# Routing stage of a one-core decoder layer: block plan with one block per partition, group masks in one instruction

### Which function is being tuned?

```python
lg = (xt @ w_rg) + b_rg                       # 4 groups
grp = jnp.argmax(lg, axis=-1)
p_grp = jnp.take_along_axis(jax.nn.softmax(lg, axis=-1), grp[:, None], axis=-1)
le = ((xt @ w_re) + b_re).reshape(N, 4, 8)     # 8 experts in each group
le = jnp.take_along_axis(le, grp[:, None, None], axis=1)[:, 0]
top_p, top_i = lax.top_k(jax.nn.softmax(le, axis=-1), 2)
gate = p_grp * (top_p / jnp.sum(top_p, axis=-1, keepdims=True))
expert = grp[:, None] * 8 + top_i
# the 4096 (token, expert) pairs are sorted by expert, each expert's are padded
# to whole blocks; dest is the slot of a pair, block_expert the expert of a block
dest = pstart[e_sorted] + (jnp.arange(A) - start[e_sorted])
block_expert = jnp.minimum(jnp.searchsorted(pend, block_start, side='right'), 31)
yb = lax.map(lambda a: (silu(a[0] @ w1[a[1]]) * (a[0] @ w3[a[1]])) @ w2[a[1]], (xs, block_expert))
```

### What was edited?

The masks of the four groups are made by one instruction instead of four, in three places. The plan is computed with block p on partition p: `ends` is compared with the block's number and with the number before it, the two sums give the block's expert and that of the block before, and their difference is `fresh`. Four small TensorE products (with the identity, and with the strictly lower triangle `before` for the running count) turn these columns into rows of PSUM on partition 0. The rows are made into `plan` on partition 0 only, after the fourth one-hot operand of the loop, and the remainder by LOADED comes from a multiplication and a shift instead of compares and a sum. GpSimd makes one constant more (14 in place of 13 steps).

```diff
--- before.py
+++ after.py
@@ -1796,7 +1796,7 @@
...
 
-def route(nc, logits, slot_gate, slots, plan, w1, w3, w2, weights):
+def route(nc, ident, logits, slot_gate, slots, plan, w1, w3, w2, weights):
 
@@ -1832,21 +1832,23 @@
...
         ones = sb("ones", [P, P])
-        cmp = sb("cmp", [P, TABLE, N_EXP])
-        expert, fresh, runs = sb("expert", [P, TABLE, 1]), sb("fresh", [P, TABLE]), sb("runs", [P, TABLE])
-        zeros_b = sb("zeros_b", [P, TABLE])
+        block_of, first_block = sb("block_of", [P, 2]), sb("first_block", [P, 1])
+        passed = sb("passed", [P, 2, N_EXP])
+        expert, fresh, runs, quotient = sb("expert", [P, 2, 1]), sb("fresh", [P, 1]), sb("runs", [P, TABLE]), sb("quotient", [P, TABLE], I32)
         not_first = sb("not_first", [P, N_EXP, NT])
         both_r, before_r, ones_r = (sb(n, s, F32R) for n, s in (("both_r", [P, NT * N_EXP]), ("before_r", [P, P]), ("ones_r", [P, P])))
-        MULTIPLES = -(-(N_EXP + 2) // LOADED)
-        multiples, passed = sb("multiples", [P, MULTIPLES]), sb("passed", [P, TABLE, MULTIPLES])
+        SHIFT = 12
+        FACTOR = (1 << SHIFT) // LOADED + 1
+        assert all(r * FACTOR >> SHIFT == r // LOADED for r in range(N_EXP + 2))
         row_hot = [sb(f"row_hot{b}", [P, P]) for b in range(4)]
...
         ps_slot = ctx.enter_context(nc.psum_tensor("ro_ps_slot", [P, CH], F32))
+        ps_rows = ctx.enter_context(nc.psum_tensor("ro_ps_rows", [P, 4, P], F32))
         consts, chain, asked, counted, exped = sem("consts"), sem("chain"), sem("asked"), sem("counted"), sem("exped")
-        plan_set = sem("plan_set")
+        columns_set, rows_made, plan_set = sem("columns_set"), sem("rows_made"), sem("plan_set")
         hot, placed, rows_known, row_set = sem("hot"), sem("placed"), sem("rows_known"), sem("row_set")
...
@@ -1869,13 +1871,15 @@
...
             step(pool.iota(index_block[:, :, :], pattern=[[1, TABLE]], base=0, **kw))
-            step(pool.iota(multiples[:, :], pattern=[[LOADED, MULTIPLES]], base=LOADED, **kw))
             kw["channel_multiplier"] = 1
+            step(pool.iota(block_of[:, :], pattern=[[-1, 2]], base=0, **kw))
+            step(pool.memset(first_block[:, :], 0.0))
+            step(pool.affine_select(out=first_block[:, :], in_=first_block[:, :], compare_op=ALU.is_gt, fill=1.0, base=0,
+                                    pattern=[[0, 1]], channel_multiplier=1))
             step(pool.iota(marks[:, :, :, 0], pattern=[[S, TOP], [P, NT]], base=1, **kw))
...
             step(pool.memset(zeros32[:, :], 0.0))
-            step(pool.memset(zeros_b[:, :], 0.0))
             step(pool.memset(not_first[:, :, :], 1.0))
...
@@ -1918,8 +1922,8 @@
...
 
-            for g in range(N_GROUP):
-                step(dve.tensor_tensor(masked[:, :, g, :], lexp[:, :, g, :], g_one[:, :, g:g + 1].broadcast_to([P, NT, PER_GROUP]), ALU.mult))
+            grid = [P, NT, N_GROUP, PER_GROUP]
+            step(dve.tensor_tensor(masked[:, :, :, :], lexp, g_one[:, :, :, None].broadcast_to(grid), ALU.mult))
             step(dve.tensor_reduce(le[:, :, :], masked[:, :, :, :].rearrange("p t g e -> p t e g"), AX.X, ALU.add))
...
@@ -1934,11 +1938,10 @@
...
                     src = le_rest
-                for g in range(N_GROUP):
-                    step(dve.tensor_tensor(onehot[c][:, :, g * PER_GROUP:(g + 1) * PER_GROUP], one[c][:, :, :],
-                                           g_one[:, :, g:g + 1].broadcast_to([P, NT, PER_GROUP]), ALU.mult))
-
-            dve.wait_ge(consts, 13)
+                step(dve.tensor_tensor(onehot[c][:, :, :].rearrange("p t (g e) -> p t g e", g=N_GROUP), one[c][:, :, None, :].broadcast_to(grid),
+                                       g_one[:, :, :, None].broadcast_to(grid), ALU.mult))
+
+            dve.wait_ge(consts, 14)
             dve.tensor_copy(before_r[:, :], before[:, :]).then_inc(hot, 1)
...
@@ -1976,24 +1979,28 @@
...
 
-            step(dve.tensor_tensor(cmp[:, :, :], index_block[:, :, :].broadcast_to([P, TABLE, N_EXP]), ends[:, None, :].broadcast_to([P, TABLE, N_EXP]), ALU.is_ge))
-            step(dve.tensor_reduce(expert[:, :, :], cmp[:, :, :], AX.X, ALU.add))
+            for j in range(2):
+                step(dve.tensor_scalar(passed[:, j, :], ends[:, :], block_of[:, j:j + 1], None, ALU.is_le))
+            step(dve.tensor_reduce(expert[:, :, :], passed[:, :, :], AX.X, ALU.add))
             ex = expert[:, :, :].rearrange("p b a -> p (b a)")
             step(dve.tensor_scalar(ex, ex, float(N_EXP - 1), None, ALU.min))
-            step(dve.tensor_copy(plan[:, 0, :], ex))
-            step(dve.memset(fresh[:, 0:1], 1.0))
-            step(dve.tensor_tensor(fresh[:, 1:TABLE], ex[:, 1:TABLE], ex[:, 0:TABLE - 1], ALU.not_equal))
-            step(dve.tensor_tensor_scan(runs[:, :], fresh[:, :], zeros_b[:, :], 1.0, ALU.add, ALU.add))
-
-            step(dve.tensor_tensor(passed[:, :, :], runs[:, :, None].broadcast_to([P, TABLE, MULTIPLES]), multiples[:, None, :].broadcast_to([P, TABLE, MULTIPLES]), ALU.is_ge))
-            step(dve.tensor_reduce(expert[:, :, :], passed[:, :, :], AX.X, ALU.add))
-            step(dve.scalar_tensor_tensor(out=runs[:, :], in0=expert[:, :, :].rearrange("p b a -> p (b a)"), scalar=-float(LOADED), in1=runs[:, :], op0=ALU.mult, op1=ALU.add))
-            step(dve.tensor_copy(plan[:, 1, :], runs[:, :]))
-            step(dve.tensor_copy(plan[:, 2, :], fresh[:, :]))
-
-            step(dve.tensor_copy(plan[:, 3, :], ends[:, N_EXP - 1:N_EXP].broadcast_to([P, TABLE])))
-            step(dve.tensor_scalar(plan[:, 3, :], plan[:, 3, :], 1, None, ALU.add))
-            dve.tensor_scalar(plan[:, 3, :], plan[:, 3, :], 1, None, ALU.arith_shift_right).then_inc(plan_set, 1)
+            step(dve.tensor_tensor(fresh[:, :], ex[:, 0:1], ex[:, 1:2], ALU.not_equal))
+            dve.tensor_tensor(fresh[:, :], fresh[:, :], first_block[:, :], ALU.max).then_inc(columns_set, 1)
+
+            def set_plan():
+
+                dve.wait_ge(rows_made, 1)
+                row = lambda j: ps_rows[0:1, j, 0:TABLE]
+                step(dve.tensor_copy(plan[0:1, 0, :], row(0)))
+                step(dve.tensor_copy(plan[0:1, 2, :], row(1)))
+                step(dve.tensor_copy(runs[0:1, :], row(2)))
+                step(dve.tensor_scalar(quotient[0:1, :], row(2), float(FACTOR), None, ALU.mult))
+                step(dve.tensor_scalar(quotient[0:1, :], quotient[0:1, :], SHIFT, None, ALU.arith_shift_right))
+                step(dve.scalar_tensor_tensor(out=runs[0:1, :], in0=quotient[0:1, :], scalar=-float(LOADED), in1=runs[0:1, :], op0=ALU.mult, op1=ALU.add))
+                step(dve.tensor_copy(plan[0:1, 1, :], runs[0:1, :]))
+                step(dve.tensor_copy(plan[0:1, 3, 0:1], ends[0:1, N_EXP - 1:N_EXP]))
+                step(dve.tensor_scalar(plan[0:1, 3, 0:1], plan[0:1, 3, 0:1], 1, None, ALU.add))
+                dve.tensor_scalar(plan[0:1, 3, 0:1], plan[0:1, 3, 0:1], 1, None, ALU.arith_shift_right).then_inc(plan_set, 1)
 
...
@@ -2004,6 +2011,8 @@
...
                                          op0=ALU.is_equal, op1=ALU.mult).then_inc(hot, 1)
+                if q == 3:
+                    set_plan()
 
...
@@ -2018,6 +2027,11 @@
...
             nc.tensor.matmul(ps_total[:, :, :].rearrange("p t e -> p (t e)"), ones_r[:, :], flat, start=True, stop=True).then_inc(counted, 1)
+            pe.wait_ge(columns_set, 1)
+            nc.tensor.matmul(ps_rows[0:1, 0, :], expert[:, 0, :], ident[:, :], start=True, stop=True)
+            nc.tensor.matmul(ps_rows[0:1, 1, :], fresh[:, :], ident[:, :], start=True, stop=True)
+            nc.tensor.matmul(ps_rows[0:1, 2, :], fresh[:, :], ident[:, :], start=True, stop=False)
+            nc.tensor.matmul(ps_rows[0:1, 2, :], fresh[:, :], before[:, :], start=False, stop=True).then_inc(rows_made, 1)
             for q in range(TOP * NT):
...
@@ -2385,7 +2399,7 @@
...
                 project_out(nc, ones_col, weights["in"], x, w_out, g_ffn, w_rg, b_rg, w_re, b_re, ident, logits, scratch)
-                route(nc, logits, slot_gate, slots, plan, w1, w3, w2, weights)
+                route(nc, ident, logits, slot_gate, slots, plan, w1, w3, w2, weights)
             experts(nc, w1, w3, w2, weights, ident, slot_gate, slots, plan, scratch)
```

### What does the profiler show before the change?

How to read it: one execution, slowest core, us unless ns; L and a number is a source line. 1 busy time by engine, 2 the same in 40 slices (tenths; PEclk the granted TensorE clock), 3 DMA queues, 4 the chain that set the end, 5 groups by cost and what they waited for, 6 DMA issues and landing times. The chain is left out here.

```text
span 2926.2 us, 36955 instructions
## 1 busy us (share of the span) xinstructions
PE 2607.1 (89%) x11850; PEld 2081.8 (71%) x11850; DVE 1452.0 (50%) x1803; ACT 1034.6 (35%) x1370; POOL 978.5 (33%) x567
## 2 busy tenths in 40 slices
PE   7999998999999999588888887799989948999996
PEld 5877776888888888455555565588768837777774
DVE  5367754431000000246555554676443368888884
ACT  5222312121111111055555555200021117788884
POOL 2211111111121121056565566343242223344443
PEclk9999999999999999689898988899989969999998
DMA  6233321112222221423333330777554329888884
GB/s 184 75 104 101 104 76 47 45 42 72 68 77 70 68 79 61 94 53 73 73 73 73 73 73 19 242 213 216 136 197 169 138 108 372 293 279 261 289 269 100
DMA packets 245519, 377.38 MB, mean 129 GB/s; under 512 B 38064, under 2 KB 154800, under 8 KB 234160
## 3 DMA queue, kind: packets, MB, share of 16 engines
q1 hardware_dynamic: 231904, 334.40, 36.4%
q0 software_dynamic: 13536, 41.96, 5.6%
HBM read 315.21 MB, written 112.46 MB: 146 GB/s over the span
## 5 line engine op out<-in xcount | busy, mean ns | idle before, releaser
L358 PE MATMUL p_main<-hT_hi,p_w_hi 128*128 128x512 f32 x1504 | 607.2, 404 | 0.0
L358 PE MATMUL p_main<-hT_hi,p_w_lo 128*128 128x512 f32 x1504 | 586.7, 390 | 0.0
L358 PE MATMUL p_main<-hT_lo,p_w_hi 128*128 128x512 f32 x1504 | 586.2, 390 | 0.0
L1010 POOL TENSOR_TENSOR at_p_lo<-at_probs,at_p_hi 128x1024 fp32r<-128x1024 f32 (+1 forms) x160 | 348.6, 2192 | 266.4 <-ACT at_p_hi L1161 265.4
L98 POOL TENSOR_TENSOR p_w_hi<-p_w_raw,ones_col 128x1024 fp32r<-128x1024 f32 x49 | 94.2, 1923 | 919.4 <-PE p_main L358 857.3
L358 PEld LDWEIGHTS p_main<-hT_lo,p_w_hi 128*128 128x128 f32 x1504 | 282.8, 188 | 67.2 <-issue 10.5
L358 PEld LDWEIGHTS p_main<-hT_hi,p_w_hi 128*128 128x128 f32 x1504 | 282.8, 188 | 67.0 <-issue 10.7
L358 PEld LDWEIGHTS p_main<-hT_hi,p_w_lo 128*128 128x128 f32 x1504 | 282.6, 188 | 59.7
L1197 DVE TENSOR_REDUCE at_least<-at_a 128x1 f32<-128x512 f32 (+2 forms) x320 | 180.9, 600 | 175.3 <-PE at_a L1094 116.1
L1157 ACT ACTIVATE at_probs<-at_st 128x1024 f32<-128x1024 f32 (+1 forms) x160 | 150.4, 940 | 292.5 <-PE at_st L1118 144.9
L2296 DVE TENSOR_TENSOR ex_in_lo<-ex_raw_in,ex_in_hi 128x1024 fp32r<-128x1024 f32 x184 | 216.8, 1221 | 40.8 <-ACT ex_in_hi L2225 40.5
(11 more groups left out here) (288 smaller groups left out, 5056.9 us busy)
## 6 DMA issues: line engine op xcount, KB each, us to landing
ex_raw_in<-in_w_dram SPq DMA_DIRECT2D x92, 1024.0 KB
ex_raw_out<-in_w_dram SPq DMA_DIRECT2D x46, 1024.0 KB
p_w_raw<-in_w_in_dram SPq DMA_DIRECT2D x49, 512.0 KB, 4.4
branch_gates<-p_arena SPq DMA_DIRECT2D x96, 256.0 KB, 2.1
me_gate<-branch_gates SPq DMA_DIRECT2D x32, 768.0 KB, 7.1
me_w_raw<-in_w_branch_dram SPq DMA_DIRECT2D x16, 768.0 KB, 9.4
me_y_lo<-branch_out SPq DMA_DIRECT2D x12, 1024.0 KB, 10.3
p_arena<-in_x_dram SPq DMA_DIRECT2D x16, 512.0 KB, 4.0
```

What stands on the lines that cost most here:

```text
L358: m = nc.tensor.matmul(main[c][:, :], w[b][:, k, :], h[:, k, cols], start=(n == 0), stop=(n == 3 * KD - 1))
L1010: pool.tensor_tensor(p_lo[t % 3][:, :, left:CH], probs[t % 2][:, :, left:CH], p_hi[t % 3][:, :, left:CH], ALU.subtract).then_inc(low, 1)
```

### How fast was the old version?

| | us |
| --- | --- |
| device time, median of 3 runs | 2916.81 |
| lowest and highest | 2915.58, 2920.79 |
| the profiled execution's own time | 2927.89 |
| its span | 2926.2 |
| PE busy in the span | 2607.1 (89%) |
| DVE busy | 1452.0 (50%) |
| ACT busy | 1034.6 (35%) |
| POOL busy | 978.5 (33%) |

### What was expected?

One VectorE chain was taken to set the time, with TensorE and the DMA queues nearly still. 8.1 + 1.7 - 2.7 = 7.1 us less, 2916.8 - 7.1 = 2909.7 us, 8 in 10 between 2904 and 2916.

### Did it help?

New time over old: 0.9978, so close to no change.

The change makes the kernel faster by 0.22%: the median is 2916.08 us against 2921.94 us for the kernel before, 20 runs each, ratio 0.9978 with a 95% interval of 0.9967 to 0.9988. As a share of 2921.94 us that is 6.4 us, from 3.5 to 9.6; the two medians themselves lie 5.9 us apart. (The three runs of before that stood ahead of the prediction gave 2916.81; with seventeen more the median is 5 us higher.)

A forecast was written before the change was run, and what follows sets the result against it.

The forecast's parts named there:

- Where the limit lies: Routing ahead of the expert stage: one VectorE chain sets the time, so what it saves moves the end.
- The plan: Ahead of the one-hot loop: 9.5 us become six steps of at most 128x64, 1.4 us, so 8.1 us go.
- The masks: VectorE's group masks: twelve of 128x128 become three of 128x512, 3.9 against 2.2 us, 1.7 us less.
- Given back: In the one-hot loop: ten small VectorE steps, 2.3 us, and four row products, mostly hidden; 2.7 us charged for both.
- No slack in the loop: One-hot loop: TensorE busy throughout, 64 instructions in 13.48 us, so nothing to hide the ten steps behind.
- The gather: Row gather before the expert stage: issued 7 us earlier, it may overlap the weight loads' tail; small.
- the earlier weight loads: Before the expert stage: weight loads issued about 6 us earlier, their tail perhaps overlapped by the gather; small.
- The way to the other side: Expert stage start: shifted clock, transfer order or code placing costs 12 us, giving 2922 us; slower given 0.04.

### Why was the prediction right?

The main cause of the 6.4 us (0.22%, interval 0.12% to 0.33%) by which the time fell is that the plan of the blocks, with one block on each partition, leaves VectorE's serial chain almost empty between the destinations and the first one-hot: 1.61 us where 9.68 us stood. The routing stage as a whole, to the first expert product, fell from 58.69 to 51.84 us.

- **Where the limit lies.** The prediction said that a single VectorE chain sets the end of routing and that what it saves moves the end. Shown: with 19.6 us of comparisons that nobody reads put into that chain the first expert product came 20.0 us later, and the rest of the kernel took 500.38 us, within the 499 to 505 us of all eight profiles.
- **The plan, forecast at 8.1 us saved, gave 8.07.** Six small steps of 0.16 to 0.29 us replace two instructions of 2.42 us over 128x2176, two of 1.0 us over 128x816 and the small ones with them. The form gives this, not the place: with the old form moved to the new place, inside the loop, the chain took 45.45 us, against 45.27 us with the same masks and the plan in its old place.
- **The masks, forecast at 1.7 us, gave 1.73**, and 1.72 with the masks changed alone.
- **Given back, forecast at 2.7 us, measured at 2.38 us, but made up otherwise.** The prediction put 2.3 us on the ten steps inside the one-hot loop and only 0.4 on the four row products, as most of these were to fall while VectorE fills the first four buffers. The row products did run then (2380.10 to 2381.90), but they kept TensorE from the loop's own products, which began 1.94 us after the first operand and not 0.50. With the ten steps moved behind the loop it still took 14.48 us, 1.1 us more than the 13.37 before, and VectorE waited 1.24 us for a free buffer. With them inside VectorE stopped for 2.63 us, 0.48 us of it waiting for the row products, and the loop took 1.3 us more again, 15.75 us. So the row products cost 1.1 us and the steps only 1.3, because the steps run in a stop that would be there without them. That both errors nearly cancel is luck. The clock blurs the split by some tenths: it rose 6.3 us after the loop's start before, 8.5 after the change, and 4.9 with the steps behind the loop.
- **No slack in the loop.** The prediction took TensorE to be busy through the whole loop. That holds while the clock is mostly at half (6.77 of 7 us in the kernel before). At full clock TensorE was busy for 5.66 of 6 us and VectorE for all 6, so there the operands set the pace; TensorE's weight loads waited up to 0.3 us at a time for one of GpSimd's.
- **The gather, put down as small, cost 0.56 us.** It is used 5.22 us after its issue, not 4.65. The weight loads were still moving in both kernels, but the gather moved by 7.4 us and the loads by 5.7, so that it now follows the last of them by 8.5 us instead of 10.2. In all seven profiles where the loads are issued ahead of the gather the two go together: 4.62 to 4.65 us where the distance was 10.0 to 10.2 us, 5.22 to 5.63 us where it was 8.5. This was left out of the sum. With the 8.07, the 1.73, less 2.38 and 0.56, and some hundredths in the untouched stretches, 6.85 us remain; the forecast was 7.1.
- **The absolute time was a shade off.** 2909.7 us was forecast, 2904 to 2916, and the median was 2916.08, at the range's very edge. The sum came out, its base did not: three runs of the kernel before had a median of 2916.81 us, twenty had 2921.94 us. The range didn't allow for a base that could move by 5 us; the forecast change of -7.1 us was inside the measured interval of -9.6 to -3.5.
- **What the prediction passed over.** It treated the earlier weight loads as harmless company. They are a condition of the gain: with the ten plan steps behind the loop the chain was as short (39.96 us), but the first expert product came 61.91 us after the start of the stage, 3.2 us later than in the kernel before, and the ratio to it was 1.0011 (0.9992 to 1.0031), on a chip where the changed kernel had 0.9981 (0.9961 to 1.0001). Routing didn't end before SyncE had issued six loads, 5.1 us after the first, and the gather issued into their traffic was used after 8.9 us. In the changed kernel the last load was issued 6 us before the slots were ready.
- **The way to the other side didn't happen.** No loss of 12 us by clock or order showed. A smaller loss of another kind did: with the masks put back to one instruction a group, one GpSimd operand of the loop took 2.44 us, TensorE waited 1.39 us for it, and the loop took 17.38 us, not 15.75. TensorE's granted clock fell to half during that wait, and so was not its cause.

That the remaining execution contributes nothing is shown only within its own spread from profile to profile, 5 us for the 500 us of experts and 38 us, over all chips, for the 2360 us before routing. What ties the timed 6.4 us to the routing stage is that the stage in the profile is shorter by 6.85 us and that the instructions elsewhere are the same.

### What carries over to other kernels?

A small table that every partition computes alike can be computed with one entry per partition, and turned into a row by a product with the identity. The long free dimension (the elements that a step handles in each partition) is gone, and with it most of the step's time: 2.42 us over 128x2176, 0.29 us and less over 128x64 and smaller. The products have a price too, where they stand in the queue ahead of the loop's own. When such work is moved into a loop, ask which engine feeds the loop; on that engine the move of the old plan saved nothing here (45.45 us against 45.27), and only less work did. Before moving the producer of a DMA later, find everything that waits for its issue, the end of the stage included, and not just the first use of the data.

### What did the hardware show that I had not expected?

**GpSimd beside VectorE.** The first two GpSimd operands of the loop took 3.43 us together before and 1.24 us after, though their code is the same. Before, they ran next to VectorE's 2.42 us comparison of two 128x2176 operands in SBUF; this is the kernel before:

```profile
2385.32 3.43 POOL L1890 TENSOR_SCALAR ro_row_hot<-ro_index_row,ro_row_f 128x128 f32<-128x128 f32 x2 [19.30 <-DVE ro_row_f L1976]
```

The pair that ran beside the same comparison with the old plan inside the loop took 3.27 us, and with the comparisons put back ahead of the new plan 3.43 us. It cost nothing there, as the loop's products waited for VectorE's steps anyway. The Trainium skill, "SBUF — State Buffer", section "SBUF: two separate sides", says that a VectorE instruction with two SBUF inputs and a GpSimd instruction that reads SBUF lock each other out of a shared port pair for a whole instruction. The 2.2 us that the pair loses, next to an instruction of 2.42 us, agree with that.

On a path it does cost. With the masks put back one operand inside the loop took 2.44 us, where the changed kernel's took 0.60 to 0.98, and TensorE waited 1.39 us for it. No VectorE instruction beside it was longer than 0.35 us; eight of them ran in a row, and the operand was done 0.5 us after the last had ended (2420.17 and 2419.70), as it was 0.5 us after the single long comparison of the kernel before. Why GpSimd did not come in between two of the eight is not shown.

**The clock inside a short loop.** The one-hot loop begins at half clock (0.50, 1.2 GHz) after some 20 us with almost no TensorE work, and in seven of the eight profiles the clock rises to full 3.6 to 9.4 us later, in the kernel before 6.3 us. With the old plan inside, which stops VectorE's operands for 9.4 us after the fourth, it was 16.55 us. When it rises differs between profiles of kernels with the same loop (3.8 and 6.3 us; 8.5 and 9.1 us). An early rise can be lost again: in the one profile that showed it the clock had risen 3.6 us after the loop's start and fell 3.4 us later, while TensorE waited for the slow GpSimd operand, and stayed at half for 6.8 us.
